# A sparse-attention decoder layer on eight cores: own rows of x loaded transposed, and their norms applied as ScalarE reads the projections

## The chip, the cores and the metric

The kernel runs on the 8 cores of one Trainium2 chip. Each core has five engines with queues of their own: TensorE (PE in the profile; its weight loads are PEld), VectorE (DVE), ScalarE (ACT), GpSimd (POOL) and SyncE (SP, which only issues transfers here). They meet through semaphores alone. The metric is the time of the slowest core in microseconds of the device, as the median of several runs.

## What is computed

A hybrid decoder layer over x of 4 x 4096 x 1024 in float32. Cut to what matters here:

```python
def rms_norm(x, gain):
    y = x * lax.rsqrt(jnp.mean(x * x, axis=-1, keepdims=True) + EPS)
    return y * gain

h = rms_norm(x, norm_gain)                      # norm over the 1024 columns
proj = h @ w_in                                 # 3420 columns, split:
(q_n, kc, vc, ks, vs, kw, vw, gate_logits, z_n,
 q_d, k_d, v_d, qi, ki, wi, z_d) = split_columns(proj, IN_WIDTHS)
# group A: compressed, selected and window attention of q_n (8 heads), gated
# group B: an indexer (qi, ki, wi) picks 256 keys per query; q_d attends to them
o = concatenate([o_nsa * silu(z_n), o_dsa * silu(z_d)])
y = x + o @ w_out
```

The norm multiplies a row of x by one number. That number may stand before the projection or behind it. The gain, one number per column of x, is folded into the weights.

## The kernel before

**Work per core.** Two cores share one batch entry. Each holds all 4096 rows for the keys (32 tiles of 128 rows, x_all; on cores with even number they are shifted by one tile) and answers for every second tile, 16 tiles of its own (x_own). In the order of x_all the own tile i is tile 2i+1 on every core.

**Phase 1, the key projection (0 to about 250 us)** runs over the 32 tiles t. ACT squares the tile and sums it (`rms`), takes the root; DVE inverts it (`rms` of DVE, into a small buffer st_a that two tiles share); ACT scales x with it (`scale_x`), PE transposes, ACT copies the transposed tile hT to SBUF, PE projects it to keys and values. Meanwhile POOL casts the weights of the later phases.

**The opening (about 250 to 306 us)** is a list, OPENING, that PE and ACT walk through: the compressed keys and values (bias, hid, cmpo, kcs, kct) mixed with the front work of the own tiles 0 and 1.

**The loop (from 306 us)** has 16 blocks. Block i holds the attention of own tile i over key tiles of 128 keys: the steps cmp (compressed) and win (window), then dsa and sel (2i+2 steps each), then cmp and win of the next tile. In a step PE computes scores, ACT takes the exponential into ET, PE multiplies with the values. PE issues the scores two steps ahead, into two pairs of PSUM banks. At the start of block i come the indexer's products for tile i+1 (ACT's results RR and junk); DVE collects them in SC, searches a threshold in 11 passes and writes the mask negd(i+1), without which dsa of tile i+1 can't begin. Tiles below 6 have their indexer sums made by DVE, the others by PE.

**The front work of tile j** produces its queries:

- SP loads its rows into xt (`load_x2`).
- ACT squares them (`x_front`), at a step that the table X_FRONT sets: for j below 7 the second dsa step of block j-2, from tile 7 on the second window step of tile j-2, at the end of block j-3.
- POOL turns the sum into a factor and writes the scaled xn_b (`x_norm`), the first half of the buffer xh.
- PE transposes it (piece "xT"), ACT copies it to hT_b, the second half of xh, PE projects 284 columns (piece "qi": indexer queries, gates, weights) and 4 x 512 columns (pieces "q" and "z", in quarters).
- ACT reads the results from PSUM (`read_out_job`): kqi, G, wi; kq twice; z through Silu, or from tile 7 on through Tanh into xh (called zt) and a halved copy into xt, which DVE combines (`gate_z`).
- POOL norms and rotates the queries (`index_query`, `query_gains`, `q_norm`), a chain of some 12 us per q_norm.

The pieces of tile i+2 are spread by `spread` over the steps of block i (FILL), behind the transposes qT of tile i+1 and ahead of the output projection of tile i-1. They use two PSUM banks in turn; a piece waits until the bank's last content is read.

POOL's own order in block i, from i = 2: x_norm(i+2), the mixing of tile i-1 (once the indexer sums of tile i+1 are collected) and of tile i, then index_query(i+2) and the two q_norm(i+2). In blocks 0 and 1 x_norm(i+2) stands behind the mixing. In the opening it is x_norm(0), q_norm(0,0), x_norm(1), q_norm(0,1).

Nearly every operation is recorded under the line of a helper, so the tables name tiles: s_xhb<-s_xt is x_front on ACT and x_norm on POOL, p_ff<-s_i,s_xhb the transposes, s_xhb<-p_ff the copy to hT_b (16 times) or the Tanh (9 times), p_ff<-s_wQb,s_xhb the projections, p_pp<-s_QdT,s_KT the scores of a dsa step.

Of the kernel before, what the change touches and what calls it, by code (L numbers as in the profile page):

```python
# [267 lines left out]
def build():  # L268
# [29 lines left out]
    with ExitStack() as es:  # L298
# [735 lines left out]
        def _(e):  # L1034
# [105 lines left out]
            def read_out_job(key):  # L1140
                kind, j, w = key[0:3]
                e.wait_ge(p_F, JOB[key] + 1)
                if kind == "z" and j >= TANH_FROM:
# [108 lines left out]
        def _(e):  # L1252
# [24 lines left out]
            def rms(t):  # L1277
                e.wait_ge(a_rms, t + 1)
                e.reciprocal(out=st_a[t % 2][:, 2:3], in_=st_a[t % 2][:, 1:2]).then_inc(v_rx, 1)
# [609 lines left out]
```

## Time and profile before

| | us |
|---|---|
| median of 3 runs | 1467.7 (1466.8 to 1469.0) |
| profiled execution, its time | 1468.9 |
| its span, slowest core (4) | 1467.4 |
| spans of the eight cores | 1460.5 to 1467.4 |
| busy: PE / ACT / DVE / POOL | 1164 / 1120 / 1018 / 741 |

The span runs from the first to the last instruction of a core. Busy time of PE is modelled and overlaps between matmuls, so a share near 90% means that PE hardly rests. Times of rows are microseconds from the span's start. In a row of the timeline the first number is the start, the second the duration of the merged instructions; the bracket at the end is how long the engine had stood idle, and what released it.

### The profile page before, as it was taken

To read this page: it belongs to the slowest core of one execution; us is meant where nothing else is said; L and a number is where in the kernel's file an instruction comes from. 1 tells how busy PE (TensorE), PEld (TensorE's weight loads), DVE (VectorE), ACT (ScalarE), POOL (GpSimd) and SP (SyncE) were. 2 spreads that over 40 slices of the span, in tenths; PEclk is the share of its full clock that TensorE was granted. 3 is DMA by queue.
4 is the path that set the end of the run, shared out by engine and by line. 5 is a ranking of instruction groups with operands and counts; after the bars stand their busy time and mean duration, and the time that the engine had idled before them with its cause. 6 is when DMAs were issued, how large, how long until landed. Compare 5 with 4: busy or idle time off the path is not lost.

```text
span 1467.4 us, 35536 instructions; the slowest of 8 cores (1460.5 to 1467.4 us)
## 1 busy us (share of the span) xinstructions
PE 1164.4 (79%) x10816; PEld 615.1 (42%) x10984; DVE 1017.6 (69%) x1700; ACT 1120.4 (76%) x1435; POOL 740.7 (50%) x899
## 2 busy tenths in 40 slices
PE   2776676766677767888889898988989889888896
PEld 1444454532333333434444444443434434445443
DVE  2666666328868888878777778695977949769601
ACT  2777774355567767788888889888898988889786
POOL 2468775577777658657564545452715327020200
PEclk9899997887788999999999999999999999999899
DMA  7577663320011010010000000101010010000001
GB/s 230 154 173 178 178 172 110 113 63 20 20 49 36 15 49 31 6 49 18 33 29 22 31 19 18 33 18 33 2 49 2 18 33 2 18 17 2 30 6 40
DMA packets 37763, 77.56 MB, mean 53 GB/s; under 512 B 6864, under 2 KB 16080, under 8 KB 37200
## 3 DMA queue, kind: packets, MB, share of 16 engines
q1 hardware_dynamic: 37584, 75.27, 18.2%
q8 instruction: 100, 1.64, 0.5%
q14 instruction: 79, 0.65, 0.2%
HBM read 66.87 MB, written 8.39 MB: 51 GB/s over the span
## 4 chain that ended last, share of the span: by engine, by line
PE 46%; ACT 17%; issue 13%; DVE 11%; POOL 6%; DMA 6%; ACTq 1%; SPq 0%; DVEq 0%; POOLq 0%
PE p_pp L710 24%; PE p_ff L710 12%; ACT s_ET L1036 8%; PE p_oo L710 7%; DVE s_junk L1457 5%; DMA s_wst<-wQ 3%; ACT s_RR L1036 2%; PE p_ff L713 2%; ACT s_xhb L1036 2%; POOL s_wQb L1629 2%; DMA s_xta<-x_all 2%; POOL s_ktmp2a L1636 1%; DVE s_kbufa L1256 1%; ACT s_junk L1036 1%; POOL s_ktmpb L1657 1%
## 5 line engine op out<-in xcount | busy, mean ns | idle before, releaser
L1036 ACT ACTIVATE s_ET<-p_pp 128x1024 bf16<-128x1024 f32 x644 | 645.5, 1028 | 115.8 <-PE p_pp L710 102.2
L1457 DVE TENSOR_SCALAR_CACHE_REDUCE s_junk<-s_SC,s_thr 128x512 uint8<-128x512 f32 (+14 forms) x165 | 429.7, 2604 | 18.0 <-DVE s_thr L1261 0.6
L710 PEld LDWEIGHTS p_oo<-s_Vaug,s_ET 128*128 128x128 bf16 x4960 | 230.9, 99 | 171.4 <-issue 58.6
L710 PE MATMUL p_oo<-s_Vaug,s_ET 128*128 128x65 bf16 x4960 | 259.2, 196 | 14.5 <-ACT s_OcmpA L1036 9.5
L710 PE MATMUL p_pp<-s_QMT,s_KT 128*128 128x512 bf16 x509 | 158.3, 387 | 31.8 <-ACT s_ET L1036 22.3
L710 PE MATMUL p_ff<-s_wQb,s_xhb 128*128 128x512 bf16 (+1 forms) x598 | 156.1, 373 | 33.0 <-ACT s_xhb L1036 19.4
L710 PE MATMUL p_pp<-s_i,s_negd 128*128 128x512 bf16 x497 | 160.6, 398 | 7.8 <-issue 7.3
L1657 POOL TENSOR_TENSOR s_OselA<-s_OselA,s_cfB 128x512 f32<-128x512 f32 x15 | 15.8, 1054 | 290.5 <-DVE s_SC L1402 204.3
L710 PE MATMUL p_pp<-s_QdT,s_KT 64*128 64x512 bf16 x544 | 110.0, 399 | 13.1 <-ACT s_RR L1036 4.0
L1261 DVE TENSOR_SCALAR s_thr<-s_thr,s_widths 128x1 f32<-128x1 f32 x330 | 80.5, 244 | 36.3 <-DVE s_junk L1457 0.5
L1256 DVE TENSOR_TENSOR s_xr<-p_ff,s_xr 128x512 f32<-128x512 f32 x32 | 21.9, 688 | 101.9 <-PE p_ff L710 101.9
L1402 DVE COPY s_SC<-p_ff 128x512 f32<-128x512 f32 (+1 forms) x60 | 39.3, 668 | 75.6 <-PE p_ff L710 70.1
L1657 POOL TENSOR_TENSOR s_ktmpb<-s_ktmpb 128x256 f32<-128x256 f32 (+2 forms) x192 | 69.9, 364 | 27.6 <-POOL s_ktmpb L1657 0.2
L710 PE MATMUL p_pp<-s_wKb,s_hTa 128*128 128x448 bf16 (+1 forms) x384 | 83.1, 371 | 0.0
L710 PE MATMUL p_pp<-s_KT,s_QiT 64*128 64x512 bf16 (+1 forms) x284 | 55.4, 381 | 34.5 <-ACT s_ET L1036 16.9
L710 PE MATMUL p_ff<-s_wOb,s_mixT 128*128 128x512 bf16 x236 | 75.3, 413 | 2.2 <-ACT s_mixT L1036 1.1
L710 PEld LDWEIGHTS p_ff<-s_wQb,s_xhb 128*128 128x128 bf16 x640 | 51.9, 101 | 57.9 <-issue 38.0
L1635 POOL TENSOR_TENSOR s_ktmp2a<-s_kbufa,s_csa 128x256 f32<-128x256 f32 x32 | 37.8, 1180 | 74.1 <-DVE s_kbufa L1256 74.1
L710 PEld LDWEIGHTS p_pp<-s_QMT,s_KT 128*128 128x128 bf16 x544 | 42.2, 98 | 75.8 <-issue 54.9
L1036 ACT ACTIVATE s_junk<-p_pp 128x1024 bf16<-128x1024 f32 (+1 forms) x70 | 66.9, 1000 | 2.2 <-PE p_pp L710 1.5
L1036 ACT ACTIVATE s_RR<-p_pp 128x1024 bf16<-128x1024 f32 (+1 forms) x72 | 66.9, 980 | 1.1 <-PE p_pp L710 0.9
L713 PE MATMUL p_ff<-s_i,s_krota 128*128 128x128 bf16 x160 | 15.8, 236 | 64.1 <-DVE s_KT L1314 64.1
(206 smaller groups left out, 2151.7 us busy)
## 6 DMA issues: line engine op xcount, KB each, us to landing
s_xta<-x_all SPq DMA_DIRECT2D x32, 512.0 KB, 5.4
s_wst<-wQ SPq DMA_DIRECT2D x32, 291.5 KB, 4.3
s_wst<-w SPq DMA_DIRECT2D x32, 256.0 KB, 3.8
s_xt<-x_own SPq DMA_DIRECT2D x16, 512.0 KB, 3.7
s_xr<-x_own SPq DMA_DIRECT2D x16, 512.0 KB, 3.6
y<-s_xr SPq DMA_DIRECT2D x15, 512.0 KB, 2.8
s_wst<-wO SPq DMA_DIRECT2D x16, 256.0 KB, 3.2
s_csa<-cs_all SPq DMA_DIRECT2D x32, 64.0 KB, 1.9
```

The lines of the kernel that those rows point to most:

```text
L710: return e.matmul(out, lhsT=lhsT, rhs=rhs, start=start, stop=stop, skip_group_check=True)
L713: return e.transpose(out=out, in_=in_, identity=ident)
L1036: return e.activation(out=out, in_=in_, func=func, **kw)
L1256: return e.tensor_tensor(out=out, in0=in0, in1=in1, op=op)
L1261: return e.tensor_scalar(out=out, in0=in0, scalar1=s1, scalar2=s2, op0=op0, op1=op1)
L1402: e.tensor_copy(out=scs, in_=FF[:, ch % 2, 0:w]).then_inc(v_F, 1)
L1457: e.tensor_scalar(out=junk8[:, 0:n], in0=SC[:, 0:n], scalar1=thr[:, 0:1], scalar2=None, op0=ALU.is_ge, op1=ALU.add, accum_out=thr[:, 1:2]) ...
L1629: e.tensor_scalar(out=dst, in0=wst[n % 3][:, 0:w], scalar1=ngain[:, row:row + 1], scalar2=None, op0=ALU.mult).then_inc(g_cast, 1)
L1635: e.tensor_tensor(out=ktmp2[:, 0:n, 0:32], in0=kb[:, 0:n, 32:64], in1=sA, op=ALU.mult)
L1636: return e.tensor_tensor(out=ktmp2[:, 0:n, 32:64], in0=kb[:, 0:n, 0:32], in1=sB, op=ALU.mult)
L1657: return e.tensor_tensor(out=out, in0=in0, in1=in1, op=op)
```

## The change

The host also passes the own rows transposed (xT_own: per tile 128 x 1024, partition p of chunk c holding column 128c+p of x). `load_x2` loads that instead of x_own, POOL casts it to bf16 straight into hT_b (`cast_x`), and x_front, x_norm, the piece "xT" and its copy are gone. DVE keeps the inverse norms of all 32 tiles in RS in phase 1. At its end it writes those of the own tiles into RSx, times 1, -1 and 0.5. ACT multiplies by them as it reads qi, q and z.

cast_x(j) overwrites hT_b, so it waits until PE has done z of tile j-1, and from tile 8 on until DVE has combined z of tile j-1.

```diff
-    X_FRONT[FIRST["dsa", i_] + 1 if i_ < FRONT_EARLY_FROM else FIRST["win", i_] + 1] = i_ + 2
...
-    return [("xT", j, 0, LAST), ("qi", j, 0, LAST)], [(k, j, w, part) for k in "qz" for w in range(2) for part in range(LAST + 1)]
+    return [("qi", j, 0, LAST)], [(k, j, w, part) for k in "qz" for w in range(2) for part in range(LAST + 1)]
...
-                e.dma_start(out=xt[:], in_=x_own[j * 128:(j + 1) * 128, :]).then_inc(d_x2, 16)
+                e.dma_start(out=xt[:], in_=xT_own[j, :, :]).then_inc(d_x2, 16)
...
-                act(xn_a[k][:], xt_a[t % 3][:], AF.Copy, scale=st_a[k][:, 2:3]).then_inc(a_xn1, 1)
+                act(xn_a[k][:], xt_a[t % 3][:], AF.Copy, scale=RS[:, t:t + 1]).then_inc(a_xn1, 1)
...
-            def x_front(j):
-                e.wait_ge(d_x2, 16 * (j + 1))
-                if j >= 1:
-                    e.wait_ge(p_F, JOB["xT", j - 1, 0] + 1)
-                if j > TANH_FROM:
-                    e.wait_ge(v_z, j - TANH_FROM)
-                act(xn_b, xt[:], AF.Square, accum_out=st_b[:, 0:1]).then_inc(a_x2, 1)
...
-                    act(zt.rearrange("p (a b) -> p a b", b=512), FF[:], AF.Tanh, scale=0.5)
+                    act(zt.rearrange("p (a b) -> p a b", b=512), FF[:], AF.Tanh, scale=RSx[:, 2, j:j + 1])
...
-                    act(xt[:].rearrange("p (a b) -> p a b", b=512), FF[:], AF.Copy, scale=0.5).then_inc(a_F, 1)
+                    act(xt[:].rearrange("p (a b) -> p a b", b=512), FF[:], AF.Copy, scale=RSx[:, 2, j:j + 1]).then_inc(a_F, 1)
...
-                    act(kqi[:].rearrange("p a b -> p (a b)"), B[:, 0:256], AF.Copy)
-                    act(G[j % 3][:], B[:, 256:280], AF.Exp, scale=-1.0)
-                    act(wi[j % 2][:], B[:, 280:284], AF.Copy).then_inc(a_F, 1)
+                    act(kqi[:].rearrange("p a b -> p (a b)"), B[:, 0:256], AF.Copy, scale=rs)
+                    act(G[j % 3][:], B[:, 256:280], AF.Exp, scale=RSx[:, 1, j:j + 1])
+                    act(wi[j % 2][:], B[:, 280:284], AF.Copy, scale=rs).then_inc(a_F, 1)
...
+            own = RS[:].rearrange("p (i k) -> p i k", k=2)[:, :, 1]
+            e.wait_ge(v_rx, NT)
+            for n, factor in enumerate((1.0, -1.0, 0.5)):
+                ts(RSx[:, n, :], own, factor, None, ALU.mult).then_inc(v_rs, 1)
...
-            def x_norm(j):
-                e.wait_ge(a_x2, j + 1)
-                e.wait_ge(d_x2, 16 * (j + 1))
-                ordered(e.tensor_scalar(out=st_b[:, 1:2], in0=st_b[:, 0:1], scalar1=1.0 / 1024.0, scalar2=EPS, op0=ALU.mult, op1=ALU.add))
-                ordered(tt(st_b[:, 2:3], st_b[:, 1:2], mhalf[:, 0:1], ALU.pow))
-                e.tensor_scalar(out=xn_b, in0=xt[:], scalar1=st_b[:, 2:3], scalar2=None, op0=ALU.mult).then_inc(g_xn, 1)
+            def cast_x(j):
+                e.wait_ge(d_x2, 16 * (j + 1))
+                if j >= 1:
+                    e.wait_ge(p_F, JOB["z", j - 1, 0] + 1)
+                if j > TANH_FROM:
+                    e.wait_ge(v_z, j - TANH_FROM)
+                e.tensor_copy(out=hT_b.rearrange("p a b -> p (a b)"), in_=xt[:]).then_inc(g_xn, 1)
...
-            x_norm(0)
+            cast_x(0)
             query_gains(0)
             q_norm(0, 0)
-            x_norm(1)
             q_norm(0, 1)
+            cast_x(1)
```

In POOL's opening, q_norm(0,1) (it begins with the read of s_kq1 and ends with the write of s_qrd) stood behind x_norm(1):

```order
158 L1657 TENSOR_TENSOR s_QM0<-s_ktmpb,s_qrs 128x2x4x64
159 L1662 TENSOR_SCALAR s_st1b<-s_st1b 128x1
160 L1657 TENSOR_TENSOR s_st1b<-s_st1b,s_mhalf 128x1
161 L1664 TENSOR_SCALAR s_xhb<-s_xt,s_st1b 128x1024
162 L1657 TENSOR_TENSOR s_ktmpb<-s_kq1 128x512
```

It now stands ahead of the cast of tile 1, which comes last before the indexer query of tile 1:

```order
167 L1616 TENSOR_TENSOR s_ktmp2b<-s_kq1,s_gcs 128x8x32
168 L1637 TENSOR_TENSOR s_ktmpb<-s_kq1,s_gcs 128x512
169 L1637 TENSOR_TENSOR s_ktmpb<-s_ktmpb,s_ktmp2b 128x512
170 L1637 TENSOR_TENSOR s_qrd<-s_ktmpb,s_qrs 128x2x4x64
171 L1645 CAST s_xhb<-s_xt 128x1024
172 L1615 TENSOR_TENSOR s_ktmp2b<-s_kqi,s_csb 128x4x32
```

The three rows of tile 1's norm became one, and it moved behind the second q_norm.

On PE in block 8, at the front work of tile 10, the transposes (s_i,s_xhb) and the 284 columns lay in two successive dsa steps:

```order
955 L710 MATMUL p_oo<-s_Vaug,s_ET 128x65 x8
956 L713 MATMUL p_ff<-s_i,s_xhb 128x128 x8
957 L710 MATMUL p_pp<-s_QdT,s_KT 128x512 x2
958 L710 MATMUL p_pp<-s_i,s_negd 128x512 x2
959 L710 MATMUL p_oo<-s_Vaug,s_ET 128x65 x8
960 L710 MATMUL p_ff<-s_wQb,s_xhb 128x284 x8
```

Now the 284 columns come in the place of the transposes:

```order
946 L704 MATMUL p_oo<-s_Vaug,s_ET 128x65 x8
947 L704 MATMUL p_ff<-s_wQb,s_xhb 128x284 x8
948 L704 MATMUL p_pp<-s_QdT,s_KT 128x512 x2
949 L704 MATMUL p_pp<-s_i,s_negd 128x512 x2
950 L704 MATMUL p_oo<-s_Vaug,s_ET 128x65 x8
```

The eight transposes are gone, and the projection moved up by one step.

## Rows read from the trace of the kernel before

**Rows 1.** Stretches: bounds, length, busy us of PE, PEld, DVE, ACT, POOL; clock; DMA.
```profile
300.00:400.00 100.00, 65.34 (x460) 31.42 (x464) 68.17 (x162) 57.54 (x76) 72.93 (x103) 0.80 0.14 38
900.00:1000.00 100.00, 86.12 (x829) 42.87 (x846) 78.17 (x106) 88.00 (x101) 40.38 (x53) 1.00 0.08 25
```

**Rows 2.** Timeline of blocks 0 and 1: PE, POOL and DVE around tiles 2 and 3.
```profile
341.35 1.01 PE L713 MATMUL p_ff<-s_i,s_xhb 128*128 128x128 bf16 x8 [2.84 <-POOL s_xhb L1664]
370.73 0.81 DVE L1260 TENSOR_SCALAR s_SC<-s_RR,s_wi 128x256 f32<-128x256 bf16 x1 [1.37 <-ACT s_RR L1036]
384.97 0.19 POOL L1662 TENSOR_SCALAR s_st1b<-s_st1b 128x1 f32<-128x1 f32 x1
386.05 2.85 POOL L1664 TENSOR_SCALAR s_xhb<-s_xt,s_st1b 128x1024 bf16<-128x1024 f32 x1 [0.18 <-POOL s_st1b L1657]
389.14 1.01 PE L713 MATMUL p_ff<-s_i,s_xhb 128*128 128x128 bf16 x8 [5.38 <-POOL s_xhb L1664]
391.53 2.90 PE L710 MATMUL p_ff<-s_wQb,s_xhb 128*128 128x284 bf16 x10 [1.37 <-ACT s_xhb L1036]
404.55 1.15 DVE L1261 TENSOR_SCALAR s_negd<-s_SC,s_thr 128x768 bf16<-128x768 f32 x1 [0.18 <-DVE s_thr L1256]
413.20 0.39 PE L710 MATMUL p_pp<-s_QdT,s_KT 64*128 64x512 bf16 x2
```

**Rows 3.** Timeline: DVE's masks of tiles 4 and 5, and PE's first scores behind them.
```profile
517.31 1.71 DVE L1261 TENSOR_SCALAR s_negd<-s_SC,s_thr 128x1280 bf16<-128x1280 f32 x1 [0.17 <-DVE s_thr L1256]
519.42 0.39 PE L710 MATMUL p_pp<-s_QdT,s_KT 64*128 64x512 bf16 x2 [2.48 <-DVE s_negd L1261]
575.63 1.31 DVE L1261 TENSOR_SCALAR s_negd<-s_SC,s_thr 128x1536 bf16<-128x1536 f32 x1 [0.18 <-PE p_pp L710]
580.63 0.39 PE L710 MATMUL p_pp<-s_QdT,s_KT 64*128 64x512 bf16 x2
```

**Rows 4.** Groups over the span: count, busy us, mean ns; idle us before them, releasers.
```profile
L1664 POOL TENSOR_SCALAR s_xhb<-s_xt,s_st1b 128x1024 bf16<-128x1024 f32 x16 | 45.7, 2854 | 2.8 <-POOL s_st1b L1657 2.8
L1036 ACT ACTIVATE s_xna<-s_xta,s_st1a 128x1024 bf16<-128x1024 f32 x32 | 36.8, 1150 | 6.6 <-DVE s_st1a L1279 6.6
L1036 ACT ACTIVATE s_xhb<-p_ff 128x1024 bf16<-128x1024 bf16 (+1 forms) x25 | 25.8, 1033 | 14.2 <-PE p_ff L713 14.2
L1036 ACT ACTIVATE s_xhb<-s_xt 128x1024 bf16<-128x1024 f32 x16 | 16.9, 1056 | 1.8 <-DMA s_xt<-x_own 1.8
L1627 POOL CAST s_wOb<-s_wst 128x512 bf16<-128x512 f32 x16 | 13.0, 838 | 0.0
```

**Rows 5.** Timeline from block 7 on: PE's transposes, ACT's square, PE's waits behind squares.
```profile
721.10 0.61 PE L713 MATMUL p_ff<-s_i,s_xhb 128*128 128x128 bf16 x8
766.48 0.39 PE L710 MATMUL p_pp<-s_KT,s_QiT 64*128 64x512 bf16 x2 [0.77 <-ACT s_ET L1036]
1177.37 1.06 ACT L1036 ACTIVATE s_xhb<-s_xt 128x1024 bf16<-128x1024 f32 x1
1178.41 1.94 ACT L1036 ACTIVATE s_ET<-p_pp 128x1024 bf16<-128x1024 f32 x2
1179.58 0.39 PE L710 MATMUL p_pp<-s_KT,s_QiT 64*128 64x512 bf16 x2 [1.21 <-ACT s_ET L1036]
```

**Rows 6.** Timeline of the opening: PE at tiles 0 and 1, end of POOL's q_norm(0,1).
```profile
263.20 0.62 PE L713 MATMUL p_ff<-s_i,s_xhb 128*128 128x128 bf16 x8
266.45 2.05 PE L710 MATMUL p_ff<-s_wQb,s_xhb 128*128 128x284 bf16 x8 [2.63 <-ACT s_xhb L1036]
294.61 2.05 PE L710 MATMUL p_ff<-s_wQb,s_xhb 128*128 128x284 bf16 x8 [2.63 <-ACT s_xhb L1036]
298.13 1.04 POOL L1657 TENSOR_TENSOR s_qrd<-s_ktmpb,s_qrs 128x512 bf16<-128x512 f32 x1
```

**Rows 7.** Who waited for whom, 600 to 1300 us: total us, times, longest.
```profile
PE p_ff L713 <- ACT s_xt L1036: 13.6, 9, 1.9
PE p_ff L710 <- ACT s_xhb L1036: 7.2, 9, 1.7
```

More of the change, by code:

```diff
@@ L84 @@
 SUMS_FROM = 6
-FRONT_EARLY_FROM = 5
-X_FRONT = {}
-for i_ in range(NQ - 2):
-    X_FRONT[FIRST["dsa", i_] + 1 if i_ < FRONT_EARLY_FROM else FIRST["win", i_] + 1] = i_ + 2
 FILL = {}
@@ L275, in build @@
     x_own = din("x_own", [NQ * 128, 1024])
+    xT_own = din("xT_own", [NQ, 128, 1024])
     wK_d = din("wK", [128, 8, 1088])
@@ L330, in build @@
         qrs = sbuf(es, "qrs", [128, 2, 8])
-        st_b = sbuf(es, "st1b", [128, 4])
+        RS = sbuf(es, "RS", [128, NT])
+        RSx = sbuf(es, "RSx", [128, 3, NQ])
         G = [sbuf(es, "G%d" % k, [128, 24]) for k in range(3)]
@@ L474, in build @@
         a_KcT = sem("a_KcT")
-        a_x2 = sem("a_x2")
+        v_rs = sem("v_rs")
         a_exp = sem("a_exp")
@@ L885, in piece @@
             def piece(kind, j, w, part):
-                if kind == "xT":
+                if kind == "qi":
                     e.wait_ge(g_xn, j + 1)
-                    transpose_job((kind, j, w), [xn_b[:, c * 128:(c + 1) * 128] for c in range(8)])
-                elif kind == "qi":
-                    e.wait_ge(a_F, READ["xT", j, 0])
                     project_job((kind, j, w), 0, hT_b, wQb, 2048, 284, 1)
@@ L996, in _ @@
                 elif kind != "kcs":
-                    if (kind, j) == ("xT", 0):
+                    if (kind, j) == ("qi", 0):
                         e.wait_ge(a_hT1, NT)
-                    elif (kind, j) == ("qi", 0):
                         e.wait_ge(v_KT, NT)
@@ L1150, in read_out_job @@
                         e.wait_ge(g_mix, j - 2)
-                    act(Zs[j % 3][:].rearrange("p (a b) -> p a b", b=512), FF[:], AF.Silu).then_inc(a_F, 1)
+                    act(Zs[j % 3][:].rearrange("p (a b) -> p a b", b=512), FF[:], AF.Silu, scale=RSx[:, 0, j:j + 1]).then_inc(a_F, 1)
                     return
                 T, B = FT[BANK[key]], FF[:, BANK[key], :]
-                if kind == "xT":
-                    act(hT_b, T, AF.Copy).then_inc(a_F, 1)
-                elif kind == "qi":
+                rs = RSx[:, 0, j:j + 1]
+                if kind == "qi":
                     if j >= 2:
@@ L1168, in read_out_job @@
                         e.wait_ge(g_qr, 2 * (j - 1) + w + 1)
-                    act(kq[w][:].rearrange("p a b -> p (a b)"), B, AF.Copy).then_inc(a_F, 1)
+                    act(kq[w][:].rearrange("p a b -> p (a b)"), B, AF.Copy, scale=rs).then_inc(a_F, 1)
                 elif kind == "qiT":
@@ L1219, in _ @@
                     read_out_pieces([(kind, j, w, part)])
-                    if (kind, j, w, part) == ("q", 0, 1, LAST):
-                        x_front(1)
             compressed_done(e)
@@ L1278, in rms @@
                 e.wait_ge(a_rms, t + 1)
[L1279 removed]
+                e.reciprocal(out=RS[:, t:t + 1], in_=st_a[t % 2][:, 1:2]).then_inc(v_rx, 1)
             def key_squares(t):
@@ L1769, in _ @@
                     if i + 2 < NQ:
-                        x_norm(i + 2)
+                        cast_x(i + 2)
                     sums_done(e, i + 1)
@@ L1776, in _ @@
                     if not apart:
-                        x_norm(i + 2)
+                        cast_x(i + 2)
                     index_query(i + 2)
@@ L1871, in make_in_maps @@
         m["x_own"] = np.ascontiguousarray(x[b][rows])
+        m["xT_own"] = np.ascontiguousarray(x[b][rows].reshape(NQ, 128, 8, 128).transpose(0, 3, 2, 1)).reshape(NQ, 128, 1024)
         maps.append((m, b, rows))
```

6 lines of the change are left out of this document (1 added, 5 removed).

## The prediction

> **What bounds the kernel now.** I read four views in this order: the stretches with busy time and granted clock, the groups of instructions, the timeline of each engine around the lines that change, and who waited for whom. Tile j is the j-th tile of the core's own rows (0 to 15); block i is the attention work of tile i, and its dsa part starts when DVE has written the mask negd(i).
>
> From 600 us on PE and ACT are both close to full: in 900 to 1000 PE is busy 86.1 us and ACT 88.0, with the granted clock at full speed [rows 1]. Each waits for the other in turn; DVE has its mask ready before PE asks for it. In 300 to 400 nothing is full: PE 65, ACT 58, DVE 68, POOL 73 of 100 us, with a granted clock of 0.80, between its two levels, so part of that work ran at 1.2 GHz [rows 1]. There the end is set by a chain that goes from engine to engine: POOL normalizes x, PE transposes it, ACT copies it, PE projects it. PE stood still 2.84 us for POOL at tile 2 and 5.38 us at tile 3 [rows 2]. From block 2 to block 4 DVE's threshold search sets the pace: PE waits 2.48 us for negd(4) and starts right behind it [rows 3].
>
> **What the change removes and adds.** Per tile it takes away one square on ACT (1056 ns), one copy of the transposed x on ACT (1033 ns), eight transposes on PE (0.61 us together) and POOL's two small operations with the 2854 ns scaling [rows 4, 5]. It adds a cast on POOL and a scale operand, read per partition, in 105 ScalarE readings: five per tile for kqi, G, wi and the two kq (80), one for z in tiles 0 to 6 (7) and two in tiles 7 to 15 (18). Three small DVE operations at the end of the key projection stand ahead of a memset that DVE follows with a wait; I cost them at nothing. The DMA moves the same bytes in the same shape, and it is queued at the same places of SP, behind cast_x, which ends earlier than x_norm.
>
> The cast: no row has 1024 columns. 512 columns of the same kind took 838 ns, so 1.65 us is my value; the scaling it replaces, 2.85 us, is the upper end [rows 4]. POOL's step goes from 3.93 us (384.97 to 388.90) to 1.65, 2.3 us less [rows 2].
>
> The scale operand: the one ScalarE form with it took 1150 ns, and the square of the same size without it 1056 [rows 4]. I take 0.1 us per reading, 10.5 us over all, and 0 as the lower end, since no row reads PSUM with it. The Trainium skill (ScalarE: Activation LUTs, What ACT_TABLE_LOAD costs) speaks against the change here: it adds about 93 ns per such operand, for every function. By that rule the readings cost 9.8 us of ACT in all; what of it lies on the path is the question below.
>
> **The opening (250 to 306 us).** PE goes from the hidden layer to the transposes of tile 0, waits 2.63 us for ACT's copy, then projects; at tile 1 the same again, so 0.6 + 2.6 = 3.2 us each could go [rows 6]. Tile 0's 3.2 us are gained. At tile 1 the gain meets a new wait. The change puts cast_x(1) behind q_norm(0,1) on POOL, where x_norm(1) stood ahead of it. Before, q_norm(0,1) ended at 299.17 (298.13 + 1.04) [rows 6]. It moves up by 3.9 (x_norm is gone ahead of it) and by 3.2 (its input comes earlier), to 292.1; the cast ends at 293.7, and PE can project at 293.85 against 294.61 now. **0.8 us** remain of 6.4. Behind that wait stand the second half of the compressed values and the first queries, so all of the loop starts 0.8 us earlier and no more. If the cast costs 2.85 us, PE starts 0.4 us later than now.
>
> **Blocks 0 and 1 (306 to 413 us).** At tiles 2 and 3 PE waits for POOL, and POOL works without a gap behind it. POOL's part shrinks by 2.3 us, and the time from PE's transposes to its projection, 389.14 to 391.53, goes altogether, 2.4 us [rows 2]. That is 4.7 us for each of the two tiles, since tile 3's cast is queued behind tile 2's q_norm. With the opening 10.2 us are offered. The cap is DVE: negd(2) is done at 404.55 + 1.15 = 405.70, and PE uses it only at 413.20 [rows 2]. The mask comes 0.8 earlier with the opening and up to 1.0 by the square of tile 3, which stands ahead of the reading for which DVE waited 1.37 us at 370.73 [rows 2]. With some 0.4 us from mask to PE (519.02 to 519.42 [rows 3]) PE can start at 404.3. So **8.9 us** by then, the smaller of the two.
>
> **Blocks 2 and 3** end on negd(3) and negd(4); what PE and ACT save turns into a longer wait than the 2.48 us. Nothing is gained.
>
> **Block 4** ends with negd(5) ready at 576.94 and PE there at 580.63 [rows 3]. PE and ACT save a square (1.0), the transposes and the wait for the copy (0.6 + 1.4) and a little of tile 7's square; 3.3 us less and the mask is the last to come. I take **3.2**.
>
> **Blocks 5 to 13.** Transposes of tiles 7 to 15: 9 x 0.61 = 5.5 us of PE [rows 5]. PE's waits for the copy in this stretch: 7.2 us in 9 places [rows 7]. The squares of tiles 8 to 15 stand between two exponentials, at the last steps of the window part, where ACT is late: behind them PE waits 0.77 us (tile 10) to 1.21 us (tile 15), and ACT is held 1.04 us (1177.37 to 1178.41) [rows 5]; 8 x 0.9 = 7.2. Against that, the two z readings hold PE already (13.6 us in 9 places [rows 7]), so their operands lie on the path: 9 x 0.2 = 1.8. Of the other 45 readings most stand where ACT then waits for PE; I charge a fifth, 1.0. Sum 5.5 + 7.2 + 7.2 - 1.8 - 1.0 = **17.1**. Blocks 14 and 15 have no front work.
>
> **Sum.** 8.9 + 3.2 + 17.1 = 29.2 us. The profiled execution had a span of 1467.4 us and a time of 1468.9, the median of the runs is 1467.7; 1467.7 - 29.2 = **1438.5 us**, 2.0% faster.
>
> **Rivals.** (A) As above, 1432 to 1445, chance 0.60. Its width is the cast (2.85 us instead of 1.65 makes the front part 6.6 instead of 8.9, so 1440.8), the squares between 0.77 and 1.04, and the readings.
>
> (B) The operands lie on the path everywhere. For it: with the copies gone PE is less late, and ACT becomes the engine that others wait for. Against it: ACT's net load still falls, by 2.1 - 0.6 us per tile. All 10.5 us instead of the 2.8 charged give 1446.2. Chance 0.12.
>
> (C) The removed stalls also keep the clock up. For it: the clock is 0.80 exactly where PE stands still for POOL, and full where it doesn't [rows 1]. PE's 65 us in 300 to 400 would shrink by about 10 at 0.95; half of it on the path gives 1433.5. Chance 0.12. Against it: from block 2 to 4 the idle time only moves to the mask.
>
> (D) The search becomes the bound later on too. The slack at block 5 is 3.7 us, and a late tile saves some 2. If the slack is used up in half of the blocks, the late part halves: 1447. Chance 0.10.
>
> (E) Slower. PE has less work between its waits and drops to 1.2 GHz more often. The Trainium skill (TensorE: Matmul & The Clock Gate, What's actually happening) says that the clock follows activity and is held back by default. It decides above the 29.2 us gained: in 600 to 1300 PE is busy some 610 us (86 of each 100), so a granted clock lower by 0.048 throughout eats the gain; by 0.06 it gives 1475. The removed work is 5.5 us of those 610, which speaks against it. Chance 0.03.
>
> (F) No change: the removed steps were hidden behind the exchange of PE and ACT, and PE's own wait only gets another name. That gives 1465 to 1470. The waits for the copy speak against it. Chance 0.03.
>
> A to D lie between 1430 and 1449, with over 8 in 10 of the chance when their own spread is counted; that is my range. A measurement of this kernel tells 0.2% (3 us) from no change: faster 0.94, same 0.03, slower 0.03.
>
> **What the profile after would show.** Right: PE's first 284-column job of tile 1 at about 293.9, with PE waiting for POOL's cast; no wait for POOL or ACT ahead of that job at tiles 2 and 3; PE at the mask of block 2 near 404, with longer waits for negd at blocks 3 and 4; the dsa part of block 5 near 568.5, of block 14 near 1251; z readings 1.12 us instead of 1.03. Wrong: the cast near 2.9 us, the squares' 0.9 us showing up as a wait of ACT for PE, or a granted clock in 600 to 1300 that isn't what it was.

## The result, and the profile after

| | before | after |
|---|---|---|
| median, us | 1468.3 (1466.8 to 1470.3) | 1447.5 (1446.8 to 1449.4) |
| ratio | | 0.9855, 95% interval 0.9839 to 0.9871 |
| spans of the cores in the profiled execution | 1460.5 to 1467.4 | 1441.4 to 1447.9 |
| busy: PE / ACT / DVE / POOL | 1164 / 1120 / 1018 / 741 | 1164 / 1097 / 1015 / 698 |

The changed kernel is 20.8 us faster. The forecast was 29.2 us and 1438.5; the time lies inside the range of 1430 to 1449, near its upper end.

The cores of one execution differ by some microseconds in a stage: blocks 7 to 14 took 667.7 to 673.6 us before and 659.4 to 661.1 after. So the table below takes the same marks from the timelines of all eight cores and gives the mean of each stage. Judged by that spread, a mean of the long stage is good to some 0.5 us, a difference of two means to about 1 us. "dsa i" is PE's first score of the dsa part of block i (the row p_pp<-s_QdT,s_KT behind negd(i)); the first stage starts at PE's last key transpose, the last one ends where PE begins its last projection (p_ff<-s_wOb,s_mixT). It is the ruler for every experiment further down.

Executions that a lower granted clock on one die made much longer are left out of all medians; in the profiled one of run e10 below, cores 6 and 7 ran so to a lesser degree (0.92), and their 672.8 and 670.4 us lift its 663.7 for blocks 7 to 14, where the other six took 661.1.

| us, mean of 8 cores | to dsa 0 | block 0 | 1 | 2, 3 | 4 | 5, 6 | 7 to 14 | from dsa 15 |
|---|---|---|---|---|---|---|---|---|
| before | 59.4 | 41.0 | 55.9 | 106.2 | 61.7 | 120.1 | 670.1 | 86.3 |
| after | 60.0 | 40.7 | 48.6 | 106.4 | 61.7 | 118.3 | 660.0 | 85.0 |
| difference | +0.6 | -0.3 | -7.3 | +0.2 | 0.0 | -1.8 | -10.1 | -1.3 |
| forecast | -0.8 | -8.1 together | | 0 | -3.2 | -3.8 | -13.3 | 0 |

(The forecast's 17.1 for blocks 5 to 13 are nine tiles of 1.9: two in blocks 5 and 6, seven behind.)

The stretches of [rows 1], slowest core (3) of the kernel after; columns as there:

```profile
300.00:400.00 100.00, 68.26 (x500) 31.73 (x494) 65.12 (x155) 58.55 (x75) 73.03 (x109) 0.86 0.13 37
900.00:1000.00 100.00, 90.19 (x841) 42.22 (x837) 78.90 (x121) 89.55 (x100) 35.91 (x48) 1.00 0.10 31
```

The granted clock in the early stretch is 0.86 here and was 0.80 in the slowest core before. Over all eight cores it is 0.78 to 0.86 against 0.74 to 0.80, on the mean 0.82 against 0.78. In the late one it was at full speed already, and both PE and ACT are still near full.

The groups that answer to [rows 4], over the span:

```profile
L1645 POOL CAST s_xhb<-s_xt 128x1024 bf16<-128x1024 f32 x16 | 17.4, 1086 | 65.4 <-DMA s_xt<-xT_own 53.0 <-PE p_ff L704 11.9 <-POOL s_mhalf L1732 0.5
L1026 ACT ACTIVATE s_kq<-p_ff,s_RSx 128x512 f32<-128x512 f32 x32 | 22.0, 686 | 11.0 <-PE p_ff L704 9.8 <-PE p_ff L707 1.0
L1026 ACT ACTIVATE s_xhb<-p_ff,s_RSx 128x1024 f32<-128x1024 f32 x9 | 10.0, 1113 | 0.0
```

The cast took 1.09 us, not 1.65. The Tanh reading with its operand took 1113 ns (1024 before).

The opening, answering to [rows 6]: POOL's cast of tile 1 and PE's jobs of tiles 0 and 1.

```profile
264.44 2.87 PE L704 MATMUL p_ff<-s_wQb,s_xhb 128*128 128x284 bf16 x16
293.47 1.04 POOL L1637 TENSOR_TENSOR s_qrd<-s_ktmpb,s_qrs 128x512 bf16<-128x512 f32 x1
294.45 1.04 POOL L1645 CAST s_xhb<-s_xt 128x1024 bf16<-128x1024 f32 x1
295.74 2.05 PE L704 MATMUL p_ff<-s_wQb,s_xhb 128*128 128x284 bf16 x8 [6.96 <-POOL s_xhb L1645]
```

Tile 0 no longer waits. At tile 1 PE stands 6.96 us for the cast behind q_norm(0,1), the wait that the prediction named. It is 5.2 to 7.0 us on five of the cores and 1.7 us on the other three.

Blocks 1 and 2, answering to [rows 2]:

```profile
339.51 3.76 PE L704 MATMUL p_ff<-s_wQb,s_xhb 128*128 128x284 bf16 x12 [0.85 <-POOL s_xhb L1645]
358.12 1.01 DVE L1237 TENSOR_SCALAR s_negd<-s_SC,s_thr 128x512 bf16<-128x512 f32 x1 [0.18 <-DVE s_thr L1232]
359.49 0.61 PE L704 MATMUL p_pp<-s_QdT,s_KT 64*128 64x512 bf16 x2 [5.78 <-DVE s_negd L1237]
368.56 0.60 ACT L1026 ACTIVATE s_OwinA<-p_oo 128x520 f32<-128x520 f32 x1
369.40 0.17 DVE L1232 TENSOR_TENSOR s_cfA<-s_sm,s_G 128x8 f32<-128x8 f32 x1 [3.93 <-ACT s_OwinA L1026]
409.48 0.39 PE L704 MATMUL p_pp<-s_QdT,s_KT 64*128 64x512 bf16 x2 [4.29 <-DVE s_negd L1237]
```

Of PE's waits for POOL and ACT at tiles 2 and 3 only 0.85 us at tile 2 are left, and in their place PE now waits for the mask of each block. The wait at 359.49 comes back to DVE: the end of the window part stands behind it on PE, ACT can evict OwinA only at 368.56, and DVE, whose next search decides negd(2), stood 3.93 us for it.

Masks 4 and 5, answering to [rows 3]; the ACT row is the first index product of tile 6:

```profile
515.68 0.61 PE L704 MATMUL p_pp<-s_QdT,s_KT 64*128 64x512 bf16 x2 [5.49 <-DVE s_negd L1237]
573.31 1.69 DVE L1237 TENSOR_SCALAR s_negd<-s_SC,s_thr 128x1536 bf16<-128x1536 f32 x1 [0.53 <-PE p_pp L704]
575.14 1.94 ACT L1026 ACTIVATE s_junk<-p_pp 128x1024 bf16<-128x1024 f32 x2 [4.26 <-DVE s_negd L1237]
576.31 0.39 PE L704 MATMUL p_pp<-s_QnT,s_KT 64*128 64x512 bf16 x2 [2.24 <-ACT s_junk L1026]
577.23 0.39 PE L704 MATMUL p_pp<-s_QdT,s_KT 64*128 64x512 bf16 x2
```

The wait for negd(4) grew from 2.48 to 5.49 us, as said. But at block 5 there is a wait that the prediction didn't have: **ACT** stands 4.26 us for negd(5). The products of tile 6 go into s_junk, the buffer that the search of tile 5 still writes, and PE's scores are queued behind them. The same row of the kernel before shows how little room there was:

```profile
577.73 1.02 ACT L1036 ACTIVATE s_junk<-p_pp 128x1024 bf16<-128x1024 f32 x1 [0.98 <-PE p_pp L710]
```

negd(5) was ready at 576.94 [rows 3], so ACT came 0.79 us behind it, not 3.7.

The mask itself is later, too. From the end of negd(4) to the end of negd(5) it was 57.92 us before (519.02 to 576.94) and is 59.68 after (515.32 to 575.00). DVE's passes take the same time; what differs is a wait ahead of them, for a piece of the output projection that PE issues behind its first scores of the dsa part. Before and after:

```profile
520.43 1.03 PE L710 MATMUL p_ff<-s_wOb,s_mixT 128*128 128x512 bf16 x4
521.57 0.69 DVE L1256 TENSOR_TENSOR s_xr<-p_ff,s_xr 128x512 f32<-128x512 f32 x1 [1.94 <-PE p_ff L710]
```

```profile
517.50 1.90 PE L704 MATMUL p_ff<-s_wOb,s_mixT 128*128 128x512 bf16 x4
519.51 0.69 DVE L1232 TENSOR_TENSOR s_xr<-p_ff,s_xr 128x512 f32<-128x512 f32 x1 [3.59 <-PE p_ff L704]
```

The same four matmuls take 1.90 us instead of 1.03. Behind its wait of 2.48 us PE had a granted clock of 1.00 (519.4 to 523.5 us); behind the 5.49 us it has 0.50, the lower of its two levels (515.65 to 519.4). One core of the kernel before shows the same by itself: core 7 waited 4.91 us for negd(4), had a clock of 0.50 behind it, its DVE stood 3.62 us, and its block 4 took 64.3 us where the other seven took 61.2 or 61.3.

Who waited for whom in 600 to 1300 us, answering to [rows 7]; total us, times, longest:

```profile
PE p_ff L707 <- ACT s_xt L1026: 13.4, 9, 2.1
PE p_ff L704 <- ACT s_mixT L1026: 10.2, 9, 1.8
PE p_pp L704 <- ACT s_ET L1026: 9.0, 24, 0.6
ACT s_junk L1026 <- DVE s_negd L1237: 4.7, 2, 2.7
```

The 7.2 us for the copy are gone. The row for s_mixT was smaller before:

```profile
PE p_ff L710 <- ACT s_mixT L1036: 6.4, 9, 1.4
```

### The profile page after: what moved, and what is told of

It reads as the page before. It is cut to its first block, busy times and chain, and to the rows that moved or that the text cites. A ratio compares the mean times of both kernels' runs of the same rounds, so it can differ in the third digit from the quotient of the medians.

```text
span 1447.9 us, 35260 instructions; the slowest of 8 cores (1441.4 to 1447.9 us)
## 1 busy us (share of the span) xinstructions
PE 1164.4 (80%) x10856; PEld 602.7 (42%) x10856; DVE 1014.5 (70%) x1703; ACT 1097.1 (76%) x1387; POOL 697.8 (48%) x867
## 4 chain that ended last, share of the span: by engine, by line
PE 43%; DVE 22%; ACT 14%; issue 12%; POOL 4%; DMA 3%; DVEq 1%; SPq 0%; ACTq 0%; POOLq 0%
PE p_pp L704 25%; PE p_ff L704 10%; PE p_oo L704 7%; DVE s_junk L1437 7%; ACT s_ET L1026 6%; ACT s_RR L1026 2%; DVE s_thr L1237 2%; DVE s_kbufa L1232 2%; DVE s_krota L1232 2%; DMA s_xta<-x_all 2%; POOL s_ktmp2a L1616 2%; DVE s_SC L1240 1%; ACT s_junk L1026 1%; PE p_ff L707 1%; DVE s_ktmpa L1232 1%
## 5 line engine op out<-in xcount | busy, mean ns | idle before, releaser
L704 PE MATMUL p_pp<-s_QMT,s_KT 128*128 128x512 bf16 x544 | 163.3, 381 | 24.0 <-ACT s_ET L1026 14.9
L704 PE MATMUL p_ff<-s_wQb,s_xhb 128*128 128x512 bf16 (+1 forms) x640 | 162.8, 369 | 24.2 <-ACT s_mixT L1026 12.9
L704 PE MATMUL p_pp<-s_i,s_negd 128*128 128x512 bf16 x544 | 168.7, 392 | 0.0
L1382 DVE COPY s_SC<-p_ff 128x512 f32<-128x512 f32 (+1 forms) x60 | 39.5, 668 | 79.3 <-PE p_ff L704 78.9
L704 PE MATMUL p_ff<-s_wOb,s_mixT 128*128 128x512 bf16 x256 | 82.9, 424 | 0.8 <-ACT s_mixT L1026 0.8
L704 PE MATMUL p_pp<-s_wKb,s_hTa 128*128 128x448 bf16 (+1 forms) x384 | 79.8, 360 | 0.0
L704 PEld LDWEIGHTS p_pp<-s_QMT,s_KT 128*128 128x128 bf16 x544 | 41.6, 97 | 72.4 <-issue 53.7
```

The costliest lines, as they stand in the source:

```text
L704: return e.matmul(out, lhsT=lhsT, rhs=rhs, start=start, stop=stop, skip_group_check=True)
L1382: e.tensor_copy(out=scs, in_=FF[:, ch % 2, 0:w]).then_inc(v_F, 1)
```

## Experiments

Times are medians, ratios are against the kernel before. The stages are those of the table above.

| stage, us | to dsa 0 | 0 | 1 | 2, 3 | 4 | 5, 6 | 7 to 14 | from 15 | time | ratio (95% interval) |
|---|---|---|---|---|---|---|---|---|---|---|
| e1 constants as scales | 59.8 | 41.1 | 48.4 | 106.3 | 61.5 | 118.6 | 657.8 | 85.4 | 1445.3 | 0.9834 (0.9795 to 0.9873) |
| e2 buffers swapped | 60.2 | 40.7 | 48.4 | 106.4 | 60.2 | 115.8 | 660.4 | 86.4 | 1447.5 | 0.9845 (0.9801 to 0.9889) |
| e3 after, 8 passes | 59.6 | 37.0 | 46.8 | 94.8 | 57.6 | 115.7 | 658.8 | 83.7 | 1427.2 | 0.9704 (0.9666 to 0.9742) |
| e4 before, 8 passes | 59.8 | 39.5 | 56.7 | 101.5 | 62.1 | 120.8 | 671.4 | 86.4 | 1465.7 | 0.9975 (0.9953 to 0.9997) |
| e5 square back | 60.3 | 40.6 | 48.5 | 106.3 | 63.3 | 117.4 | 667.0 | 86.7 | 1456.9 | 0.9916 (0.9903 to 0.9930) |
| e6 before, no square | 59.7 | 42.2 | 50.4 | 105.9 | 61.7 | 118.5 | 666.2 | 86.7 | 1459.3 | 0.9936 (0.9916 to 0.9956) |
| e7 sums on PE from 4 | 59.6 | 40.8 | 48.4 | 102.1 | 54.4 | 117.6 | 660.3 | 86.2 | 1439.0 | 0.9788 (0.9774 to 0.9803) |
| e8 two hT | 55.6 | 40.9 | 48.7 | 106.4 | 62.4 | 117.5 | 660.0 | 84.6 | 1445.0 | 0.9836 (0.9820 to 0.9852) |
| e9 transposes back | 60.5 | 41.4 | 48.7 | 106.8 | 61.5 | 118.2 | 665.8 | 86.4 | 1457.3 | 0.9926 (0.9900 to 0.9952) |
| e10 e8 + e7 | 54.7 | 40.4 | 48.4 | 101.4 | 54.3 | 117.3 | 663.7 | 86.7 | 1430.8 | 0.9757 (0.9727 to 0.9787) |
| e11 e8 + e7 + e2 | 53.7 | 41.0 | 48.4 | 101.3 | 53.9 | 115.8 | 660.6 | 84.9 | 1429.7 | 0.9733 (0.9715 to 0.9751) |
| e12 e11, sums from 3 | 53.8 | 40.8 | 49.6 | 96.7 | 53.7 | 115.9 | 663.2 | 86.1 | 1430.0 | 0.9736 (0.9721 to 0.9751) |

The theory after the first look: up to block 6 DVE's search sets the pace, and what PE and ACT save there is lost in waits for the mask; from block 7 on the gain follows PE and ACT. The rival: the removed work was mostly hidden and cost less everywhere than its price.

### Is the mask the bound in the front? (e3, e4)

```diff
+                    n_it = 8 if i + 1 < 8 else NIT
-                    for it in range(NIT):
+                    for it in range(n_it):
...
-                        if TANH_FROM <= i + 2 < NQ and it == 8:
+                        if TANH_FROM <= i + 2 < NQ and it == min(8, n_it - 1):
```

e3, the changed kernel so:

> The changed kernel with 8 search passes instead of 11 for tiles 1 to 7 (the threshold is coarser, so the masks differ slightly). Three passes take 4.7 us for 512 keys up to about 9 for 2048. If the mask bounds blocks 1 to 6 after the change, PE's own work becomes the bound there and most of the front part that the prediction counted comes back: some 10 us or more beyond the changed kernel, 1437 us or less. If the mask doesn't bound them: within 3 us of 1447.5.

e4, the same edit in the kernel before:

> The kernel before with the same 8 passes for tiles 1 to 7. There the mask bounded only blocks 1, 3 and 4 (0.8, 2.7 and 2.5 us of waiting or slack), so it should gain less than the changed kernel does: 3 to 6 us, 1463 us. The difference between this run and the changed kernel with 8 passes should be near the 29 us that the prediction counted, if the mask is what ate the front part, and stay near 20.8 us if it is not.

Three passes less gave the changed kernel 20.3 us and the kernel before 2.6. In e3 the mask of block 4 was ready at 493.64 (492.36 + 1.28), and PE came for it 3.6 us later:

```profile
492.36 1.28 DVE L1237 TENSOR_SCALAR s_negd<-s_SC,s_thr 128x1280 bf16<-128x1280 f32 x1 [0.18 <-DVE s_thr L1232]
497.20 0.39 PE L704 MATMUL p_pp<-s_QdT,s_KT 64*128 64x512 bf16 x2
```

With the search shortened the change is worth 1465.7 - 1427.2 = 38.5 us, not 20.8. So the mask swallows some 18 us of it. The stages say where (e4 minus e3): 2.5 in block 0, 9.9 in block 1, 6.7 in blocks 2 and 3, 4.5 in block 4, 5.1 in blocks 5 and 6, against 0.3, 7.3, -0.2, 0.0 and 1.8 with all passes. The expectation of "near 29 us" was too low. The late part moved too, by 12.6 instead of 10.1; no row explains those 2.5 us, and they are twice what such a difference is good to. Even with 8 passes PE of e3 still starts 0.4 us behind negd(1), so that mask still holds block 0.

### ACT's new wait for the mask (e2)

```diff
-            RR = [sbuf(es2, "RR%d" % k, [128, 2, 512], BF16)[:] for k in range(2)]
-            RR += [junk8[:, k * 2048:(k + 1) * 2048].bitcast(BF16)... for k in range(2)]
+            RR = [junk8[:, k * 2048:(k + 1) * 2048].bitcast(BF16)... for k in range(2)]
+            RR += [sbuf(es2, "RR%d" % k, [128, 2, 512], BF16)[:] for k in range(2)]
...
-                    if m % 4 >= 2:
+                    if m % 4 < 2:
```

> The changed kernel with the four buffers of the index products in another order, so that the first products of tiles 2, 3, 4, 6, 7 and 8 no longer go into the buffer that DVE's search writes. If ACT's new wait for negd (8 us in blocks 4 to 6) holds PE's next dsa part 2.2 us behind the mask, the wait goes, PE starts 0.4 us behind the mask or when its own work is done, and the dsa parts of blocks 5 to 7 begin up to 1.8 us earlier: 1445.7 us. If the wait is idle time that ACT would have had anyway: 1447.5 us, no change.

The wait went. ACT now writes into s_RR while DVE finishes negd(5), and PE starts as soon as its own work allows:

```profile
572.31 1.03 ACT L1026 ACTIVATE s_RR<-p_pp 128x1024 bf16<-128x1024 f32 x1 [1.34 <-PE p_pp L704]
572.66 1.67 DVE L1237 TENSOR_SCALAR s_negd<-s_SC,s_thr 128x1536 bf16<-128x1536 f32 x1 [0.53 <-PE p_pp L704]
575.27 0.39 PE L704 MATMUL p_pp<-s_QdT,s_KT 64*128 64x512 bf16 x2
```

Block 4 took 1.5 us less and blocks 5 and 6 2.5 less. So the buffer cost 4.0 us in these stages. Block 4 keeps only 1.5 of them: PE now starts 0.4 us behind the end of negd(5) on three cores, with the mask as the last to come, and 0.6 to 1.0 us on the others, and DVE's wait of 3.59 us ahead of the search is still there. The time is the same as without the edit, and its interval (0.9801 to 0.9889) is too wide to show 4 us; in the profiled execution 2.2 us of them remained at the end. That the wait exists and holds PE is shown; that removing it alone shortens the kernel is not.

### DVE's sums moved to PE (e7)

```diff
-SUMS_FROM = 6
+SUMS_FROM = 4
```

> The changed kernel with the index sums of tiles 4 and 5 made by PE instead of DVE (the table's boundary moved from 6 to 4). If the mask is the bound of blocks 1 to 6: DVE's sums of tile 4 (3 chunks) and tile 5 (3 chunks), some 7 to 9 us each, become copies of some 2 us, PE's waits of 5.0 us for negd(4) and the 2.2 us behind negd(5) shrink, and PE gets about 2.5 us more work per tile: 3 to 7 us off, 1441 to 1444 us. If PE or ACT is the bound there: 5 us more work of PE, 1449 to 1452 us.

1439.0 us, 8.5 less than the changed kernel, somewhat more than the 3 to 7 that the mask theory expected and against the rival. The gain is where it should be: 4.3 us in blocks 2 and 3, 7.3 in block 4, although PE has more to do there. PE came to mask 4 7.2 us behind its end (503.69 + 0.89):

```profile
503.69 0.89 DVE L1237 TENSOR_SCALAR s_negd<-s_SC,s_thr 128x1280 bf16<-128x1280 f32 x1 [0.18 <-DVE s_thr L1232]
511.76 0.39 PE L704 MATMUL p_pp<-s_QdT,s_KT 64*128 64x512 bf16 x2
```

### The opening (e8)

```diff
-        hT_b = xh[:, 1024:2048].rearrange("p (a b) -> p a b", b=128)
+        hTs = [xh[:, k * 1024:(k + 1) * 1024].rearrange("p (a b) -> p a b", b=128) for k in range(2)]
+        hT_of = [hTs[j % 2 if j < TANH_FROM else 1] for j in range(NQ)]
...
-                if j >= 1:
+                if j >= TANH_FROM:
                     e.wait_ge(p_F, JOB["z", j - 1, 0] + 1)
+                elif j >= 2:
+                    e.wait_ge(p_F, JOB["z", j - 2, 0] + 1)
...
             q_norm(0, 0)
-            q_norm(0, 1)
             cast_x(1)
+            q_norm(0, 1)
```

> The changed kernel with two buffers for the transposed x up to tile 6 and cast_x(1) ahead of q_norm(0,1) on POOL, so that PE's projection of tile 1 no longer waits for it in the opening. If that new wait is what held the opening: the 284-column job of tile 1 starts right behind the transposes of the compressed keys, 1.5 to 2 us earlier, the whole loop with it, and 1446 us. If the opening is held by DVE's casts of the weights and POOL's later q_norm(0,1) instead: no change, 1447.5 us, and the later q_norm shows up as a wait of PE for s_qrd.

The job of tile 1 follows the transposes of the compressed keys at once:

```profile
280.21 1.23 POOL L1648 CAST s_xhb<-s_xt 128x1024 bf16<-128x1024 f32 x1
292.46 0.27 PE L708 MATMUL p_oo<-s_i,s_kcr 128*128 128x128 bf16 x2 [1.51 <-DVE s_kcr L1233]
292.70 1.13 PE L705 MATMUL p_ff<-s_wQb,s_xhb 128*128 128x284 bf16 x8
```

The opening became 4.4 us shorter, over twice the 1.5 to 2 expected, and no wait for s_qrd took its place. The job itself came 2.7 us earlier on the mean of the cores (33.6 us behind the last key transpose, 36.3 in the changed kernel); where the rest comes from was not traced. The time, 1445.0, is 2.5 us under the changed kernel's, but the two intervals overlap.

### The late part: operands, square, transposes (e1, e5, e6, e9)

e1, constants in place of the operand:

```diff
-                rs = RSx[:, 0, j:j + 1]
...
-                    act(kqi[:].rearrange("p a b -> p (a b)"), B[:, 0:256], AF.Copy, scale=rs)
-                    act(G[j % 3][:], B[:, 256:280], AF.Exp, scale=RSx[:, 1, j:j + 1])
+                    act(kqi[:].rearrange("p a b -> p (a b)"), B[:, 0:256], AF.Copy, scale=1.0)
+                    act(G[j % 3][:], B[:, 256:280], AF.Exp, scale=-1.0)
```

> The changed kernel with constants 1.0, -1.0 and 0.5 as scales in the 105 readings, in place of the operand RSx (the norms are left out of qi, q and z). The readings shrink by 0.088 us each. As the prediction priced them (2.8 us on the path): 1444.7 us, ratio to the kernel before 0.984. If the late blocks follow ACT's own time and the early ones the mask: the start of block 7's dsa part stays at 691.7 us (median of the cores), and the 49 readings of tiles 9 to 15 behind it give 49 x 0.088 = 4.3 us, so 1443.2 us, ratio 0.983, and blocks 7 to 14 take 656.2 us instead of 660.6.

Blocks 7 to 14 took 657.8, 2.2 us less; the front didn't move. That is the prediction's charge for these tiles (7 x 0.2 for z and 0.8 for the rest), and half of the 4.3 us that ACT's own time would give. The time alone (0.9795 to 0.9873) tells nothing.

e5, the square back on ACT:

```diff
+            def x_front(j):
+                e.wait_ge(d_x2, 16 * (j + 1))
+                if j > TANH_FROM:
+                    e.wait_ge(v_z, j - TANH_FROM)
+                act(xn_b, xt[:], AF.Square, accum_out=st_b[:, 0:1]).then_inc(a_x2, 1)
...
+                if s in X_FRONT:
+                    x_front(X_FRONT[s])
```

> The changed kernel with ACT's square of the own rows put back at its old steps (its sum goes into a buffer that nobody reads; the load of the next tile waits for it as before). As the prediction priced it, 0.9 us for each square of tiles 10 to 15, which stand behind the start of block 7's dsa part: 5.4 us there, and nothing ahead of it, where the mask sets the end: 1452.9 us. If the whole square with its read of the sum lies on the path: 6 x 1.26 = 7.6 us, 1455.1. If the square was hidden beside PE's work: 1447.5.

e6, the kernel before without it (x_norm scales by `RS[:, 2 * j + 1:2 * j + 2]`):

```diff
-                act(xn_b, xt[:], AF.Square, accum_out=st_b[:, 0:1]).then_inc(a_x2, 1)
```

> The kernel before with the square alone taken away: POOL scales with the norm kept from the key projection, transposes, copy and the plain readings stay. Behind the start of block 7's dsa part 6 squares go, 5.4 us by the prediction's price; ahead of it POOL's step is 1.1 us shorter at tiles 2 and 3, where PE waited for it, and the masks of blocks 3 and 4 hold the rest: some 2 us. In all 1460 us. If most of the late gain of the change comes from the transposes and their copy, the late part moves by 2 us or less: 1464 us.

Six squares lie in blocks 7 to 14. Put back they cost 7.0 us, 1.2 each; taken from the kernel before they gave 3.9, 0.65 each. The forecast's 0.9 stands between. e6's time, 1459.3, met the 1460 expected, but with another split: 5.5 us of it came in block 1, where POOL's shorter step helped more than I had counted. Who waited for whom in 700 to 1350 us, first before, then after, e5 and e6:

```profile
PE p_pp L710 <- ACT s_ET L1036: 20.3, 44, 1.2
PE p_ff L710 <- ACT s_mixT L1036: 3.7, 7, 1.4
```

```profile
PE p_pp L704 <- ACT s_ET L1026: 10.7, 33, 0.6
PE p_ff L704 <- ACT s_mixT L1026: 7.5, 7, 1.8
```

```profile
PE p_pp L714 <- ACT s_ET L1036: 16.3, 36, 1.2
PE p_ff L714 <- ACT s_mixT L1036: 7.5, 7, 1.8
```

```profile
PE p_pp L709 <- ACT s_ET L1035: 12.7, 39, 0.9
PE p_ff L709 <- ACT s_mixT L1035: 3.4, 7, 1.4
```

The square shows up where the prediction looked for it, in PE's wait for the exponentials. The wait for s_mixT depends on something else: on whether the piece "xT" is in the list.

e9, the transposes back on PE, without the copy:

```diff
+                    bank_free((kind, j, w))
+                    for c in range(8):
+                        tr(FT[BANK[kind, j, w]][:, c, :], hT_b[:, c, :])
                     project_job((kind, j, w), 0, hT_b, wQb, 2048, 284, 1)
```

> The changed kernel with the eight transposes of each own tile put back on PE, ahead of its 284-column job and into the same bank; nobody reads them, and ACT's copy stays away. The prediction counted 0.61 us of PE for each of the seven tiles behind the start of block 7's dsa part, 4.3 us, and the wait for the copy apart from that. If PE's time counts in full: blocks 7 to 14 take 664.9 us instead of 660.6, in all some 1452 us. If PE's time disappears in its waits for ACT's readings, as the sum of both parts so far suggests (about 5 us where 9.9 were counted): 1 us or less behind block 7, in all 1448 us.

5.8 us behind dsa 7 for seven tiles, 0.83 each; 0.61 each was counted. 1457.3 us in all, 9.8 more than the changed kernel and more than either theory; the stages ahead of block 7 and the last one give some 3 us of the rest, and about 1 us is in no stage. PE's time is not hidden. Then the copy is what was worth little: of the 10.1 us, the squares make 7.0, the transposes 5.8, the operands -2.2, which leaves -0.5 for the copy. Reckoned from the other side (e6 to after, 6.2 us, with the same 5.8 and -2.2) it is 2.6. The forecast had 7 x 0.8 = 5.6. The copy was never put back by itself: its value is what the other terms leave, and it takes all their errors, 1 to 2 us together.

The likely place is the s_mixT row: 3.7 us in the kernel before, 7.5 after. `spread` deals the pieces over the steps of a block, and with one piece less z of a tile comes one step behind the transposes mxT at blocks 8, 9 and 12, where two steps lay between; the reading of mxT comes two steps behind it. z needs both banks, so it waits for that reading. In block 9, before and after:

```profile
885.13 0.61 PE L713 MATMUL p_ff<-s_i,s_mixed 128*128 128x128 bf16 x8
888.13 0.59 PE L710 MATMUL p_ff<-s_wQb,s_xhb 128*128 128x512 bf16 x2 [0.19 <-ACT s_mixT L1036]
```

```profile
875.43 0.61 PE L707 MATMUL p_ff<-s_i,s_mixed 128*128 128x128 bf16 x8
878.41 0.59 PE L704 MATMUL p_ff<-s_wQb,s_xhb 128*128 128x512 bf16 x2 [0.99 <-ACT s_mixT L1026]
```

A spacing that keeps two steps between them was not tried, so that it gives the 4 us back is argued, not shown.

### Together (e10 to e12)

e10 is e8 with `SUMS_FROM = 4`, e11 that with e2's buffers, e12 that with 3 in place of 4.

> Both runs that helped together: two buffers with cast_x(1) early (3.0 us by the start of block 15's dsa part) and the index sums of tiles 4 and 5 on PE (11.7 us). If they act at different places, the opening and blocks 3 to 6, they add up: 14.7 us, 1434 us. If the mask of block 1 or 2 swallows the opening's gain again: 1439 us.

> The same with the buffers of the index products in the other order as well. In the changed kernel that order took away the 2.2 us between mask and PE's dsa part in blocks 5 to 7 (3.2 us by block 15). With the sums on PE the slack at negd(6) and negd(7) is again 2.2 to 2.5 us, so 1 to 3 us more: 1432 us. If tile 5's first products, which now fall into the search's buffer, wait for negd(4) instead: 1434 us or more.

> The same with tile 3's sums on PE too (boundary 3). In the run with boundary 4, PE met negd(2) 0.4 us behind it, but negd(3) 2.4 us behind it, so block 2 no longer ends on the mask and DVE's shorter work gives nothing there, while PE gets 1.8 us more: 1433 to 1434 us, no better than boundary 4. If the mask still sets block 2's end: 1430 us.

1430.8, 1429.7 and 1430.0 us. The opening and the sums both count, as they act at different places: e10 is 16.7 us under the changed kernel, where their single gains are 2.5 and 8.5 (its interval is 4 us to either side), and its stages show 5.3 us in the opening, 5.0 in blocks 2 and 3 and 7.4 in block 4. Each of the three beats both kernels clearly; among themselves their intervals overlap. e12's blocks 2 and 3 are 4.6 us shorter than e11's. In e11 PE still starts 0.4 us behind negd(3), in e12 2.9 us or more, so the mask did still set the end of block 2. Block 1, blocks 7 to 14 and the last stage of e12 are longer by 1.2, 2.6 and 1.2 us and gave that back.

## Why the prediction was right and wrong

**Right in kind:** faster, by the removed chain of POOL, PE and ACT; PE's waits for POOL and ACT at tiles 2 and 3 gone but for 0.85 us; the new wait for the cast at tile 1; blocks 2 and 3 unchanged because the mask holds them; the operands at 2.2 us behind dsa 7, as charged. The Trainium skill's 93 ns for such an operand (ScalarE: Activation LUTs, What ACT_TABLE_LOAD costs) agrees with the rows: kq 686 against 597 ns in the kernel before, 89 ns.

**The opening, 0.8 us:** nothing of it came. Counted from PE's last key transpose, PE's job of tile 1 began at 36.3 us on the mean of the cores, as before (36.4). In the slowest cores POOL's q_norm(0,1) ended 6.0 us earlier, where 7.1 were counted. dsa 0 came 0.6 us later, which is less than the cores of one kernel differ (57.3 to 61.0 us before), so whether the new wait cost anything beyond its limit is open. e8 shows that 4.4 us could be had.

**Blocks 0 and 1, 8.1 us:** 7.6 came, and the cap that I named holds: PE came to negd(2) 6.8 us behind its end before and 0.4 us after, on the mean of the cores. Counted from the last key transpose, negd(2) came only 0.6 us earlier instead of 1.8, so dsa 2 came 7.0 us earlier instead of 8.9. And it was not the only cap. negd(1) stopped the gain of tile 2 first: before, PE had met it with 0.4 us to spare (356.58 and 357.02 in the slowest core), and it waits 5.78 now. That wait delays DVE's next search through OwinA, a ring that I didn't follow. How much of the 7.3 us in block 1 is POOL's shorter chain and how much PE's clock, part of rival (C), was not separated. The Trainium skill (TensorE: Matmul & The Clock Gate, What's actually happening) has the clock follow activity. The rows agree: with PE busy 65.7 and 68.2 us of 300 to 400 (mean of the cores) the clock is 0.78 and 0.82, and it is 0.50 behind the wait of 5.49 us. Rival (E), which rested on that rule, had the wrong sign for the whole.

**Block 4, 3.2 us, is the step that failed:** nothing came. "negd(5) ready at 576.94 and PE there at 580.63" was read as 3.7 us of slack, and both halves of that were wrong. The mask is waited for by ACT first, 0.79 us behind it, since the index products of tile 6 go into the buffer of the search; e2 gives 1.5 us of block 4 back, and 2.5 of blocks 5 and 6. And the mask does not stay where it is: the longer wait for negd(4) lets PE's clock fall, DVE gets its piece of the output projection 1.65 us later, and negd(5) comes 1.76 us later behind negd(4). Together that is 3.3 us. The first half is shown by e2; the second is read from rows, and no run took PE's wait away without changing DVE's own work. ACT's wait also cut the forecast of blocks 5 and 6 from 3.8 to 1.8.

**Blocks 7 to 14, 13.3 us:** 10.1. The mechanism held and the terms were mis-sized: squares 0.65 to 1.2 us instead of 0.9, transposes 0.83 instead of 0.61, and the copy's wait -0.5 to 2.6 us instead of 5.6, probably because a piece less in the list moved z closer to mxT.

**The rivals:** (D) named the search as the bound that would grow, but in the wrong blocks: it took some 18 us of the offered 38.5, in blocks 0 to 6. (B), the operands everywhere, fell with e1. (E) and (F) didn't happen.

## What to carry to other kernels

Slack at a semaphore is the shortest distance from its event to any engine that waits for it, and buffers shared by aliasing make hidden waiters: look for every wait on it, not only for the one on the critical engine. The event is no fixed date either: a wait ahead of it can delay the work that leads to it. When a chain is shortened, ask for each stage which other engine's result is needed at its end, and shorten that one together with it: here moving two tiles' sums from DVE to PE (one number) and a second buffer brought 17 us on top of the change's 21. And a removed piece also moves its neighbours where a formula spaces them.

## What the runs showed of the hardware

- POOL casts 1024 f32 columns to bf16 in 1.09 us on the mean, where 512 columns had taken 838 ns [rows 4]: twice the columns cost 1.3 times as much. Scaling the same 1024 columns by an operand took 2854 ns.
- Behind a wait of 2.48 us PE went on at a granted clock of 1.00; behind waits of 4.91 and 5.49 us it went on at 0.50, and four 512-column matmuls took 1.90 us instead of 1.03.
- A scale operand read per partition cost 89 ns in a reading of 512 columns (686 against 597 ns) and as much in one of 1024 (1113 against 1024).
- Eight transposes that the timeline shows as 0.61 us cost 0.83 us of the path when they were put back (e9).
